# A new order of sends and fetches on SP, and part of the first two GLU tiles' products done in the last mixer tiles

### Which function is being tuned?

```python
def s5_mixer(h, w_in, ..., w_glu):
    u = (h @ w_in).reshape(bsz, t_len, S5_GROUPS, S5_GROUP)     # 128 groups of 16
    ...                                                         # abar, bbar from the parameters
    y_meta, h_re, h_im = chunk_scan(u[:, :N_META], zeros, zeros)
    (_, y_chunks) = lax.scan(body, (h_re, h_im), u_real)        # linear recurrence over time
    y = y + d_skip * u
    z = gelu(y.reshape(bsz, t_len, MIX_WIDTH))
    vg = z @ w_glu                                              # 2048 x 4096
    return vg[..., :D_MODEL] * sigmoid(vg[..., D_MODEL:])

def reference(x, ...):
    h = concatenate([meta, x], axis=1)
    h = h + s5_mixer(rms_norm(h, norm_mix), ...)
    h = h + hier_moe(rms_norm(h, norm_ffn), ...)   # router, then all 32 experts' gate, up and down weights
    return rms_norm(h, norm_final)[:, N_META:]
```

### Which lines change?

The SP queue gets another order of the same sends and fetches. In the last mixer tiles and behind the last `y_product`, products of GLU tiles 0 and 1 with the tiles of z that exist take the place of the filler; two of the four `gelu` calls on ScalarE move from tile 15 to tile 12, and the third from behind the tiles to tile 15. The four banks 0 to 3 hold the two tiles' partial sums.

```diff
+            k_send(0, 0)
             u_fetch(1, 1)
-            k_send(0, 0)
             u_send(2, 2)
+            k_send(1, 1)
             u_fetch(2, 2)
-            k_send(1, 1)
-
-            def tiles(it):
-                for j in range(4):
-                    m = it * 4 + j
-                    if m >= 1:
-                        y_send(m - 1, j + 3)
-                        y_fetch(m - 1, j + 3)
-                    if m + 3 < KT:
-                        u_send(m + 3, j + 3)
-                        u_fetch(m + 3, j + 3)
-                    if m + 2 < KT:
-                        k_send(m + 2, j + 2)
-
-            for it in range(4):
-                tiles(it)
-            y_send(KT - 1, 3)
-            y_fetch(KT - 1, 3)
+
+            for m in range(KT):
+                j = m % 4
+                if m + 3 < KT:
+                    u_send(m + 3, j + 3)
+                if m + 2 < KT:
+                    k_send(m + 2, j + 2)
+                y_send(m, j)
+                if m + 3 < KT:
+                    u_fetch(m + 3, j + 3)
+                y_fetch(m, j)
 
             sp.wait_ge(s_z, KT)
...
                     if last and j == 0:
                         for i in range(2):
                             act.dma_start(in_slot(i), w_glu[:, 8 * i]).then_inc(ring[i], 16)
-                    if last and j == 3:
-
                         gelu(0)
                         gelu(1)
+                    if last and j == 3:
+                        gelu(2)
                     y_out(m)
...
-            gelu(2)
             gelu(3)
...
+            def glu_part(m, half, k):
+
+                if k == 0:
+                    pe.wait_ge(ring[half], (BEFORE[half] - 4 + 1) * 16)
+                if k % 4 == 0:
+                    pe.wait_ge(s_gelu, k // 4 + 1)
+                return pe.matmul(bank[2 * m + half][:, 0:N], in_slot(half)[:, k, P * m:P * m + P], zT[:, k, :],
+                                 start=(k == 0), stop=(k == KT - 1))
...
                     if last_it and j >= 1:
                         for k in range(KT):
-                            if k >= 2:
-                                keep_clock(2)
+                            if j == 1:
+                                glu_part(0, k % 2, k // 2)
+                            if j == 2 and k < 6:
+                                pe.wait_ge(s_kev, KT)
+                                glu_part(1, 0, k)
                             between(k)
...
             runs(pe, 4, tiles, 1)
+            pe.wait_ge(s_sev, KT)
+            glu_part(1, 0, 6)
+            glu_part(1, 0, 7)
             y_transpose(KT - 1)
+            for k in range(8):
+                glu_part(1, 1, k)
+            for k in range(8, 12):
+                for half in range(2):
+                    glu_part(0, half, k)
+            for k in range(8, 12):
+                for half in range(2):
+                    glu_part(1, half, k)
...
-                    first = isinstance(m, int) and m == 0
-
-                    parts = [(0, 0, 12), (1, 0, 12), (0, 12, KT), (1, 12, KT)] if first else [(0, 0, KT), (1, 0, KT)]
-                    for half, k0, k1 in parts:
-                        if k0 == 0:
+                    if isinstance(m, int) and m < 2:
+                        for half in range(2):
+                            for k in range(12, KT):
+                                last = glu_part(m, half, k)
+                    else:
+                        for half in range(2):
                             pe.wait_ge(ring[s2 + half], (it + (BEFORE[s2] - 4 + 1)) * 16)
...
```

More of the change, by code:

```diff
@@ L1002, in glu_tiles @@
                     need(pe, s_new, m - 1)
-                    first = isinstance(m, int) and m == 0
-                    parts = [(0, 0, 12), (1, 0, 12), (0, 12, KT), (1, 12, KT)] if first else [(0, 0, KT), (1, 0, KT)]
-                    for half, k0, k1 in parts:
-                        if k0 == 0:
-                            pe.wait_ge(ring[s2 + half], (it + (BEFORE[s2] - 4 + 1)) * 16)
[L1009 to L1014, removed]
+                    if isinstance(m, int) and m < 2:
[4 more added lines that the diff above has]
+                        for half in range(2):
+                            pe.wait_ge(ring[s2 + half], (it + (BEFORE[s2] - 4 + 1)) * 16)
+                            for k in range(KT):
+                                last = pe.matmul(bank[2 * (j % 2) + half][:, 0:N],
+                                                 in_slot(s2 + half)[:, k, P * (j % 2):P * (j % 2) + P], zT[:, k, :],
+                                                 start=(k == 0), stop=(k == KT - 1))
                     last.then_inc(s_glu, 1)
```

### What did one profiled run look like?

One profiled execution on the slowest core, in us unless ns is written; L12 is line 12 of the kernel. 1 busy time (PEld: TensorE's weight loads), 2 busy tenths in 40 slices (PEclk: granted clock), 3 DMA queues, 4 the chain that ended last, 5 costly groups with the idle time before them and its releaser, 6 DMA issues.

```text
span 1556.8 us, 20293 instructions
## 1 busy us (share of the span) xinstructions
PE 1443.5 (93%) x8065; PEld 885.0 (57%) x8065; DVE 436.6 (28%) x819; ACT 228.0 (15%) x502; POOL 87.4 (6%) x172
## 2 busy tenths in 40 slices
PE   5898887889999999999999999999999999997996
PEld 3687766778888884454454454454454454452542
DVE  5988666611000021121121121121121121120112
ACT  5433222220000010100000100000000000000004
POOL 3122232220000000000000000000000000000000
PEclk9999988999999999999999999999999999998998
DMA  8175566746863446899999999999999999999893
GB/s 225 28 171 114 117 125 119 169 91 193 313 220 114 136 187 248 347 427 423 428 425 424 429 425 425 429 426 425 429 425 426 429 425 425 427 426 422 378 395 118
DMA packets 140743, 479.85 MB, mean 308 GB/s; under 512 B 49328, under 2 KB 104672, under 8 KB 107264
## 3 DMA queue, kind: packets, MB, share of 16 engines
q1 hardware_dynamic: 118768, 451.63, 73.9%
q10 hardware_dynamic: 17472, 17.93, 3.9%
q0 software_dynamic: 4448, 9.56, 3.3%
HBM read 471.48 MB, written 7.59 MB: 308 GB/s over the span
## 4 chain that ended last, share of the span: by engine, by line
PE 54%; DMA 31%; SPq 8%; DVE 3%; issue 2%; ACT 1%; POOL 0%; DVEq 0%; POOLq 0%; ACTq 0%
DMA arena<-in_moe_w_down 23%; PE bank L1099 18%; PE bank L1125 13%; PE bank L1012 12%; DMA u_dram<-arena 3%; DMA y_dram<-arena 3%; SPq L351 3%; SPq L336 2%; PE bank L1055 2%; PE bank L829 2%; PE bank L1070 1%; SPq L361 1%; PE bank L941 1%; DMA arena<-k_dram 1%; DVE arena L1232 1%
## 5 line engine op out<-in xcount | busy, mean ns | idle before, releaser
L1099 PE MATMUL bank<-arena 128*64 128x512 f32 x2048 | 449.4, 596 | 9.4 <-issue 7.8
L1099 PEld LDWEIGHTS bank<-arena 128*64 128x64 f32 x2048 | 147.9, 138 | 295.7 <-issue 293.7
L1125 PE MATMUL bank<-arena 128*64 128x512 f32 x960 | 209.3, 594 | 17.1 <-DMA arena<-in_moe_w_down 17.1
L1012 PE MATMUL bank<-arena 128*128 128x256 f32 x1024 | 224.6, 380 | 0.0
L1012 PEld LDWEIGHTS bank<-arena 128*128 128x128 f32 x1024 | 193.4, 190 | 25.7
L1636 DVE TENSOR_TENSOR arena<-arena,bank 128x512 f32<-128x512 f32 x120 | 82.6, 688 | 446.6 <-PE bank L1070 446.6
L829 PE MATMUL bank<-arena 128*128 128x272 f32 x512 | 151.3, 418 | 1.6 <-DVE arena L1352 1.6
L1125 PEld LDWEIGHTS bank<-arena 128*64 128x64 f32 x960 | 69.5, 137 | 146.4 <-issue 146.0
L1055 PE MATMUL bank<-arena 128*128 128x128 f32 x1024 | 119.7, 275 | 0.0
L1055 PEld LDWEIGHTS bank<-arena 128*128 128x128 f32 x1024 | 116.9, 192 | 0.8 <-issue 0.8
L1070 PE MATMUL bank<-arena 128*128 128x256 f32 x480 | 115.9, 392 | 0.0
(11 more groups left out here) (193 smaller groups left out, 859.6 us busy)
## 6 DMA issues: line engine op xcount, KB each, us to landing
arena<-in_moe_w_gate SPq DMA_DIRECT2D x64, 2048.0 KB, 18.9
arena<-in_moe_w_up SPq DMA_DIRECT2D x64, 2048.0 KB, 23.4
arena<-in_moe_w_down SPq DMA_DIRECT2D x64, 2048.0 KB, 26.0
arena<-in_s_w_glu SPq DMA_DIRECT2D x14, 2048.0 KB, 13.4
arena<-in_s_w_in ACTq DMA_DIRECT2D x6, 2048.0 KB, 9.9
arena<-k_dram POOLq DMA_DIRECT2D x128, 64.0 KB, 4.0
arena<-in_s_w_in SPq DMA_DIRECT2D x2, 2048.0 KB, 11.5
arena<-in_s_w_glu ACTq DMA_DIRECT2D x2, 2048.0 KB, 12.7
```

Source lines behind the costliest of these rows:

```text
L1012: last = pe.matmul(bank[2 * (j % 2) + half][:, 0:N], in_slot(s2 + half)[:, k, P * (j % 2):P * (j % 2) + P], zT[:, k, :], start=(k == 0), s ...
L1099: last = pe.matmul(bank[j % 2][SL * i:SL * i + SL, :], xg[:, KT // 2 * half + k, SL * (j % 2):SL * (j % 2) + SL], gu_slot((2 * g + i) % 8) ...
L1125: last = pe.matmul(bank[4 + c % 2][SL * i:SL * i + SL, :], hid[i][:, f, :], dn_slot(u % 8)[:, f % 2, 512 * c:512 * c + 512], start=(f == 0 ...
```

### How fast was the old version?

| | |
|---|---|
| median of 3 runs | 1558.9 us (1557.09 to 1561.38) |
| profiled execution | 1558.56 us, span 1556.8 us |
| mean granted clock | 0.977 |
| PE busy | 1443.5 us, 93% |
| DVE, ACT, POOL busy | 28%, 15%, 6% |
| PE in 40 slices | 5898887889999999999999999999999999997996 |
| DMA in 40 slices | 8175566746863446899999999999999999999893 |
| chain: DMA u_dram<-arena, DMA y_dram<-arena | 3%, 3% |
| chain: SPq L351, SPq L336, SPq L361 | 3%, 2%, 1% |
| L829 PE MATMUL (u_product) | x512, 151.3 us, mean 418 ns |
| L1012 PE MATMUL (GLU) | x1024, 224.6 us, mean 380 ns |
| w_glu loads issued on ACT | x2, 2048 KB each, 12.7 us to landing |

### What was expected?

The prediction took SP's queue to bound the mixer tiles, with TensorE the limit after the change. Its terms, -17 (tiles), -9 (last tiles) and +2 (lower clock), summed to -24 us, so 1535 us, expected range 1520 to 1550.

### Faster or slower?

The kernel now needs 3.1% less time.

The changed kernel takes 1509.8 us (median; 1508.04 to 1510.7), the kernel before 1558.3 us in the same comparison: ratio 0.9685, 95% interval 0.9668 to 0.9702. That is 48.5 us less, twice the forecast 24 us, and outside the forecast range. The spans of the two profiled executions differ by the same 48.5 us (1556.8 and 1508.3).

A forecast was written before the change was run, and what follows sets the result against it.

The forecast's parts named there:

- what sets the pace: Mixer tiles: the SP queue limits, one round taking 15.26 us, of which it stands still 1.76 and 4.21 us for landings.
- the saving in the steady tiles: Mixer from tile 3 on: TensorE's 13 products fall from about 15.2 us each to 13.5 to 14.3, saving 12 to 20 us.
- the 15.2 us: Mixer from tile 3 on, before the change: what each of TensorE's 13 products was taken to cost.
- TensorE's own period: Mixer tiles: TensorE with all operands there repeats in 13.29 us and becomes the limit after the change.
- slow landings, beside the loads of w_in: Mixer tiles after the change: SP's round becomes 14 to 15 us when a load of w_in slows the landings.
- SP's round: Mixer, one y store to the next: 15.26 us falls to about 12, about 2 of 5.97 us of landings staying.
- The last mixer tiles: End of the mixer: some 8 to 10 us more saved, although early products must wait for the w_glu loads.
- SP no longer comes a tile late: Last mixer tiles: the reason given for the saving of some 8 to 10 us there.
- The wait for w_glu that the prediction named: Last mixer tiles: early products must wait for the w_glu loads, which come 12.7 us behind their issue.
- The early products bring nothing to the end: Behind the last y: 22 of 64 products leave the 27.79 us, but the third tile still waits for the router's loads.
- The idle and the lower clock behind the first two GLU tiles: Before the third GLU tile: TensorE idles about 11 us and restarts at a lower clock, losing 2 us.
- All behind it shifts as a block: Everything after TensorE's idle and restart before the third GLU tile only moves in time; no further term in the sum.

### Why was the prediction right in its direction and wrong in its size?

**The main cause is that SP's queue no longer stands still while u and y land in DRAM.** The prediction named this as what sets the pace, and the runs show it. With the new order alone the kernel took 1504.6 us (before 1558.7 in that comparison). With y stored in the same rounds, but each fetch directly behind its own store, it took 1559.4 us, no better than before. From tile 1 to tile 12 SP waited 75.7 us for landings of u and y before, and 11.8 us after. Before, it waited for other engines only 0.6 us in this stretch, so its own round set the pace. This is what the Trainium skill advises in "DMA: Bandwidth & Descriptors", section "Rules for kernel authors", for compute beside a DMA: issue early and wait for the semaphore late. The trace agrees for issues beside a DMA as well: in the changed kernel SP issues the k stores and the y store, 2.0 us, between u's store (221.26 us) and its fetch (227.55 us), and y lands under 3.6 us of u fetches.

**The step that failed: the saving in the steady tiles, forecast as 12 to 20 us, was 40.7.** The prediction took 15.2 us for a tile before and 13.5 to 14.3 after; from tile 1 to tile 12 the traces show 16.4 and 12.7 on average. Both misses go the same way, and the 40.7 us lie in the last eight of these eleven tiles, which took 17.8 us each before.
- Before: the 15.2 us were a mean over 13 products of u. From the end of the last one (284.6 us) they reach back to 87.0 us, but the first one begins at 81.35. And the first tiles, which SP did not yet hold, are in that mean; the products of tiles 1 to 4 start 12.73 us apart in the trace before, the last two of them here:

```profile
119.33 1.08 PE L829 MATMUL bank<-arena 128*128 128x272 f32 x4
...
132.06 1.08 PE L829 MATMUL bank<-arena 128*128 128x272 f32 x4
```

- TensorE's own period: the 13.29 us were read in a tile in which it did not have all its operands. A row in the middle of that tile has a wait for k from DRAM in its brackets. 13.29 - 0.49 is 12.8, and the period measured after is 12.73, the same as between those two rows.

```profile
272.24 1.08 PE L910 MATMUL bank<-arena 128*32 128x128 f32 x32 [0.49 <-DMA arena<-k_dram]
```

- The clock was left out. From tile 4 to tile 12 TensorE idled for 27.5 us before, 22.1 of it waiting for k and 5.4 for u from DRAM, and its work there took 13.3 us longer than after, at a granted clock of 0.89 in place of 1.00. So about a third of the 40.7 us is clock that came back when the idle time went; the prediction put nothing for it.
- After: the prediction let slow landings, beside the loads of w_in, lengthen tiles to over 14 us. Landings are as slow after (up to 6.9 us for a DMA of y, 7.1 before) and lengthen none: each of the eleven tiles takes 12.7 us, and no engine waits for a fetched u. SP's round was also added up too long: 15.26 us less the 4 us of landings that were to be covered is 11.3, not 12.

**The last mixer tiles: forecast 8 to 10 us, measured 6.6** (70.4 to 63.8 us from tile 12 to the last z), and not for the reason given, that SP no longer comes a tile late. With y stored a round earlier but each fetch directly behind its store this stretch took 72.7 us; with the landings covered and no early products it took 53.6. The wait for w_glu that the prediction named is there, 11.7 us in tile 13, and with the early products the stretch is 10 us longer than with the order alone.

**The early products bring nothing to the end: right.** Put in alone they left the stretch to the third GLU tile at 92.9 us (before 92.8), and on top of the new order they lengthened it from 76.9 to 87.5 us. The reason given, that the third tile waits for the router's weights whose loads SP issues after the last z, is shown too: with those loads moved ahead of the mixer the changed kernel took 1494.5 us instead of 1509.8, the third GLU tile starting 9.6 us behind the last z instead of 23.7. Even so the early products gain only 0.9 us in this stretch (73.5 us against 74.4 without them): most of what they take away behind the last y they give back waiting 11.7 us for w_glu.

**The idle and the lower clock behind the first two GLU tiles: right.** The forecast was 11 us of idle and 2 us lost; the traces show 14.1 us of idle and a third tile of 16.33 us where it took 14.06, with a granted clock of 0.70 at its start.

**"All behind it shifts as a block" failed by 6.5 us.** Where TensorE's program leaves the loop over the experts and branches, it stood twice before (3.06 and 4.78 us, no releaser) and once after (2.91 us). The four kernels with the old TensorE program show 24.6 to 25.3 us for this stretch, whatever SP's order; the three with early products 18.5 to 18.7. So it goes with the TensorE program, not with time saved before. In each of these stops one packet comes on the instruction queue, so the second stop before goes with one more block of code. The gain is thus 48.5 = 40.7 + 6.6 + 6.5, less 1.7 at the start, 1.3 behind the last z and 2.4 of slow clock (rounded).

The same terms explain why the change as a whole is slower than its better half: the order alone, at 1504.6 us, is 5 us under the changed kernel, which is 10.6 us lost between tile 12 and the third GLU tile, less about 6 us won at the branch.

### What carries over to other kernels?

When one queue does store, wait, fetch for several streams in turn, add up its round: the landings that it waits for are time of the queue, and other streams' issues belong into them. Take an engine's own period from two starts of the same instruction in tiles where no row has a wait in its brackets, and what a tile costs from two starts many tiles apart. Where TensorE idles often, look at the granted clock as well: here the idle time cost half as much again in slower work. Before moving work ahead, find what the next consumer waits for last: here 288 KB of router weights, issued late, were worth 15 us, and the work moved ahead was worth nothing while they held the next tile.

### What did the runs show of the hardware that was not expected?

- How long a load occupies the queue that issues it is not set by its size and shape alone. Behind the last z, right after two w_glu loads of 2048 KB, the coarse router weights, 32 KB, took SP 7.25 us to issue and the fine ones, 256 KB, 5.74 us. The same two loads, issued before the mixer, took 0.37 and 3.96 us. A w_glu load of 2048 KB took 0.4 to 6.2 us. Why it differs was not tried.
- A stall of TensorE with no semaphore behind it, when its program leaves a long loop and branches: 2.8 to 3.4 us in every trace, and a second one of 4.6 to 4.9 us, one or two instructions later, in just the four kernels with the old TensorE program. In each of these eleven stalls one packet of 16 KB comes on the instruction queue (q8 of the page), and in the kernel before there is none on it from 815 us to the first stall, at 1411 us. The page has 35 such packets where the second stall stands and 34 where it doesn't. So the stalls go with the loading of code; where the code falls was changed only together with the early products. The Trainium skill says in "Runtime: NRT & Kernel Launch", section "Instruction fetch mechanics", that a taken branch whose target lies outside a window of two pages must wait for a DMA fetch of the target's page. The traces agree for the first stall, with one packet inside each 2.8 to 3.4 us. The same section of the Trainium skill says that the cost of crossing into the next block of 16 KiB is mostly hidden. If the second stall is such a crossing, which no run here shows, its 4.6 to 4.9 us are not hidden.
